# Paired loaded operands of 128 columns in a state chain, and a gate product moved behind the Gram products

**Profile.** How to read it: one execution, slowest core, us unless ns; L and a number is a source line. 1 busy time by engine, 2 the same in 40 slices (tenths; PEclk the granted TensorE clock), 3 DMA queues, 4 the chain that set the end, 5 groups by cost and what they waited for, 6 DMA issues and landing times.

```text
span 2914.6 us, 68057 instructions
## 1 busy us (share of the span) xinstructions
PE 2777.3 (95%) x27476; PEld 2168.5 (74%) x27476; DVE 1720.8 (59%) x4645; ACT 1258.9 (43%) x2898; POOL 254.6 (9%) x357
## 2 busy tenths in 40 slices
PE   6999999999999999998769999999999999999977
PEld 5777777788877777785458777777878877777753
DVE  2666666666666666665416666666656666666654
ACT  1454444444444444443215444444544554444432
POOL 0100011110110001100001100011101101011000
PEclk7999999999999999999769999999999999999997
DMA  9100000000000000000660000000000000000001
GB/s 373 67 24 17 24 17 24 24 16 24 24 24 21 19 17 23 24 16 17 211 238 17 24 18 22 16 24 24 22 18 24 24 24 16 24 16 23 16 18 33
DMA packets 51131, 119.98 MB, mean 41 GB/s; under 512 B 13296, under 2 KB 22640, under 8 KB 50544
## 3 DMA queue, kind: packets, MB, share of 16 engines
q1 hardware_dynamic: 50064, 114.37, 11.2%
q10 hardware_dynamic: 736, 0.87, 0.1%
HBM read 96.83 MB, written 18.41 MB: 40 GB/s over the span
## 4 chain that ended last, share of the span: by engine, by line
PE 72%; issue 15%; DVE 7%; DMA 2%; POOL 1%; SPq 1%; ACT 1%; POOLq 0%; DVEq 0%; ACTq 0%
PE G L457 26%; PE M L770 10%; PE G L452 7%; PE M L594 5%; PE M L448 4%; PE M L607 3%; PE G L463 2%; PE G L667 2%; PE M L452 2%; DMA RB<-in_w_mod 1%; PE G L448 1%; PE M L580 1%; PE M L646 1%; PE M L566 1%; PE M L677 1%
## 5 line engine op out<-in xcount | busy, mean ns | idle before, releaser
L457 PE MATMUL G<-hT,w_in 128*128 128x128 f32 x8192 | 1009.5, 280 | 3.3 <-issue 3.3
L457 PEld LDWEIGHTS G<-hT,w_in 128*128 128x128 f32 x8192 | 956.0, 193 | 55.7 <-issue 42.2
L770 PE MATMUL M<-w_out,yT 128*128 128x512 f32 x1024 | 453.0, 596 | 6.1 <-DVE yT L1513 6.1
L770 PEld LDWEIGHTS M<-w_out,yT 128*128 128x128 f32 x1024 | 193.4, 191 | 225.5 <-issue 223.9
L452 PE MATMUL G<-w_in,hT 128*128 128x512 f32 (+1 forms) x1024 | 290.7, 437 | 0.0
L452 PEld LDWEIGHTS G<-w_in,hT 128*128 128x128 f32 x1024 | 149.4, 191 | 94.0 <-issue 91.8
L1375 DVE TENSOR_TENSOR Q<-Q,M 64x256 f32<-64x256 f32 x320 | 133.8, 418 | 125.8 <-PE M L607 122.6
L594 PEld LDWEIGHTS M<-W 64*64 64x64 f32 x4608 | 147.5, 135 | 24.3 <-issue 24.3
L1162 POOL TENSOR_TENSOR RA<-RA,small 128x1024 f32<-128x1024 f32 x32 | 60.6, 1893 | 1200.7 <-DVE small L1427 1200.7
L594 PE MATMUL M<-W 64*64 64x64 f32 x4608 | 162.5, 219 | 0.0
L1035 ACT ACTIVATE RA<-RA,small 128x256 f32<-128x256 f32 x256 | 125.8, 492 | 0.0
(11 more groups left out here) (397 smaller groups left out, 4360.5 us busy)
## 6 DMA issues: line engine op xcount, KB each, us to landing
w_in<-in_w_in SPq DMA_DIRECT2D x8, 2048.0 KB, 16.5
RA<-in_w_mod SPq DMA_DIRECT2D x16, 512.0 KB, 7.1
W<-in_w_mod SPq DMA_DIRECT2D x16, 512.0 KB, 8.0
xa<-in_x_prompt SPq DMA_DIRECT2D x16, 512.0 KB, 3.4
w_out<-in_w_out SPq DMA_DIRECT2D x2, 4096.0 KB, 18.3
G<-in_x_prompt SPq DMA_DIRECT2D x16, 512.0 KB, 3.4
x_mid<-RA SPq DMA_DIRECT2D x16, 512.0 KB, 2.7
xa<-x_mid SPq DMA_DIRECT2D x16, 512.0 KB, 3.4
```

What stands on the lines that cost most here:

```text
L457: last = mm(out[0:width, :], Win[:, k, col:col + width], H[:, k, :], start=k == 0, stop=k == KC - 1)
L770: last = mm(o[:, :], yT[:, k, :], Wout[:, k, 512 * h:512 * h + 512], start=k == 0, stop=k == KC - 1)
```

**Starting point.**

- time, median of 3 runs (lowest, highest): 2918.71 us (2916.19, 2922.24)
- the profiled execution's own time: 2916.38 us
- its span: 2914.6 us
- mean granted TensorE clock: 0.968 of full speed
- TensorE matmul busy (instructions): 2777.3 us, 95% (27476)
- TensorE weight load busy: 2168.5 us, 74%
- VectorE busy: 1720.8 us, 59%
- ScalarE busy: 1258.9 us, 43%
- GpSimd busy: 254.6 us, 9%
- chain that ended last: PE 72%, issue 15%, DVE 7%, DMA 2%

**Computes.**

```python
def wkv_step(s, inp):
    r, w, k, v, kk, a = inp
    sa = jnp.einsum("bhvk,bhk->bhv", s, -kk)
    s = s * w[:, :, None, :] + sa[..., None] * (kk * a)[:, :, None, :] + v[..., None] * k[:, :, None, :]
    return s, jnp.einsum("bhvk,bhk->bhv", s, r)
...
    s_last, y = lax.scan(wkv_step, wkv0.astype(f32), seq)
...
    gr = jax.nn.sigmoid((jnp.einsum("btnd,nde->btne", ub, lp["lru_gate_a_w"]).reshape(bsz, t, C_WIDTH)
                         + lp["lru_gate_a_b"]).astype(f32))
    gi = jax.nn.sigmoid((jnp.einsum("btnd,nde->btne", ub, lp["lru_gate_x_w"]).reshape(bsz, t, C_WIDTH)
                         + lp["lru_gate_x_b"]).astype(f32))
```

**Change tried.**

- In the right side one matmul now loads 128 columns: kappa next to r, and likewise the two Gram blocks next to each other, so the same pass over the state (or over V) also writes the output's terms to the other half of the partitions. In the next state b is loaded next to the third Gram block. k alone stays 64 columns wide. The matmuls of `outputs` are gone, 24 per tile; `right_side` and `next_state` keep 16 each.
- The order of kappa and r is swapped in the upper half, so VectorE forms `kap` and `rti` in two operations each, and the masked Gram blocks `G24` in four instead of two; the output's statistics read the other halves.
- The gate product of group C with its wait for the convolution goes from before the Gram products to between the last two steps of the query projection. Its wait for `a_ready` is dropped there; the Gram products keep theirs.

```diff
-        kap, rti = KR[:, :, 0, :], KR[:, :, 1, :]
+        kap, rti = ([KR[r, :, w if i == 0 else 1 - w, :] for i, r in enumerate(half)] for w in range(2))
...
-        bkT = W2[:, 0:2, :].rearrange("p w (u c) -> p w u c", c=HD)
+        bG = W2[:, 0:2, :].rearrange("p a b -> p (a b)").rearrange("p (u w c) -> p u w c", w=2, c=CH)
+        btU, G3T = ([bG[r, :, w if i == 0 else 1 - w, :] for i, r in enumerate(half)] for w in range(2))
+        ktU = W2[:, 2, :].rearrange("p (u c) -> p u c", c=HD)
...
                     fill(G0, H, C_Q, 512, range(0, 6))
-                    pe.wait_ge(s["conv_ready"], DONE(n))
-                    pe.wait_ge(s["a_ready"], DONE(n))
-                    for k in range(4):
-                        last = mm(M2[:, P * k:P * k + P], gatew[:, k, :], lu[:, k % 2, :], start=True, stop=True)
-                    last.then_inc(s["lru_mm"], 1)
...
-                    fill(G0, H, C_Q, 512, range(6, KC)).then_inc(s["q_mm"], 1)
+                    fill(G0, H, C_Q, 512, range(6, 7))
+                    pe.wait_ge(s["conv_ready"], DONE(n))
+                    for k in range(4):
+                        last = mm(M2[:, P * k:P * k + P], gatew[:, k, :], lu[:, k % 2, :], start=True, stop=True)
+                    last.then_inc(s["lru_mm"], 1)
+                    fill(G0, H, C_Q, 512, range(7, KC)).then_inc(s["q_mm"], 1)
...
+                    def column(p, m):
+                        return 256 + HD * (NCH * p + m)
+
                     def right_side(m):
...
                             for r, o in zip(half, HB):
-                                mm(o[r, HD * p:HD * p + HD], kap[r, u, :], prev[r, p, :], start=True, stop=False)
+                                mm(o[:, c:c + HD], KR[r, u, :, :], prev[r, p, :], start=p == 0, stop=False,
+                                   skip_group_check=True)
                             for r, o in zip(half, HB):
-                                last = mm(o[r, HD * p:HD * p + HD], G24[r, u, 0, :], Vst[r, u, :], start=False, stop=True)
+                                last = mm(o[:, c:c + HD], G24[r, u, :, :], Vst[r, u, :], start=False, stop=True,
+                                          skip_group_check=True)
...
                             for r, o in zip(half, HB):
-                                mm(o[r, c], bkT[r, 0, u, :], Ub[r, p, :], start=True, stop=False)
+                                mm(o[:, c:c + HD], bG[r, u, :, :], Ub[r, p, :], start=False, stop=False,
+                                   skip_group_check=True)
                             for r, o in zip(half, HB):
-                                mm(o[r, c], bkT[r, 1, u, :], Vst[r, u, :], start=False, stop=True)
-
-                    def outputs(m):
...
+                                last = mm(o[r, c:c + HD], ktU[r, u, :], Vst[r, u, :], start=False, stop=True,
+                                          skip_group_check=True)
...
-                    next_state(0)
-                    outputs(0).then_inc(s["s_mm"], 1)
+                    next_state(0).then_inc(s["s_mm"], 1)
...
-                    tt(kap, v4(kkv), v4(Ex), ALU.mult)
+                    for i, r in enumerate(half):
+                        tt(kap[i], v4(kkv[r]), v4(Ex[r]), ALU.mult)
...
-                    tt(rti, v4(xsr), v4(Ep[:, :]), ALU.mult).then_inc(s["bd_ready"], 1)
+                    for i, r in enumerate(half):
+                        last = tt(rti[i], v4(xsr[r]), v4(Ep[r, :]), ALU.mult)
+                    last.then_inc(s["bd_ready"], 1)
...
-                    for r, m in zip(half, gram):
-                        last = tt(G24[r], m[upper], over(mask, 1, U), ALU.mult)
+                    for w, name in enumerate(("mst", "mit")):
+                        for i, (r, m) in enumerate(zip(half, gram)):
+                            k = w if i == 0 else 1 - w
+                            last = tt(G24[r, :, k, :], m[upper, :, k, :], over(con(name)[upper, upper], 1, U), ALU.mult)
```

More of the change, by code:

```diff
@@ L239, in program @@
         NW = W1[:, 0:2, :].rearrange("p w (u c) -> p w u c", c=CH)
-        kap, rti = KR[:, :, 0, :], KR[:, :, 1, :]
+        half = [slice(0, HD), slice(HD, P)]
+        kap, rti = ([KR[r, :, w if i == 0 else 1 - w, :] for i, r in enumerate(half)] for w in range(2))
         bti, kti = BK[:, :, 0, :], BK[:, :, 1, :]
-        half = [slice(0, HD), slice(HD, P)]
         av, kkv, kmod, tmp = (W2[:, k, :] for k in range(4))
-        bkT = W2[:, 0:2, :].rearrange("p w (u c) -> p w u c", c=HD)
+        bG = W2[:, 0:2, :].rearrange("p a b -> p (a b)").rearrange("p (u w c) -> p u w c", w=2, c=CH)
+        btU, G3T = ([bG[r, :, w if i == 0 else 1 - w, :] for i, r in enumerate(half)] for w in range(2))
+        ktU = W2[:, 2, :].rearrange("p (u c) -> p u c", c=HD)
         ytm = W2[:, 0, :].rearrange("p (u v) -> p u v", v=HD)
@@ L248, in program @@
         G24 = G[:, 0, :].rearrange("p (u w c) -> p u w c", u=U, w=2)
-        G3T = G[:, 1, 0:256].rearrange("p (u c) -> p u c", c=CH)
         xr = G[:, 0:2, :].rearrange("p a b -> p (a b)")
@@ L582, in tile @@
                     for u in range(U):
-                        for r, m in zip(half, (M0, M1)):
-                            last = mm(m[r, 256 + CH * u:256 + CH * u + CH], kap[r, u, :], bti[r, u, :], start=True,
+                        for i, (r, m) in enumerate(zip(half, (M0, M1))):
+                            last = mm(m[r, 256 + CH * u:256 + CH * u + CH], kap[i][:, u, :], bti[r, u, :], start=True,
                                       stop=True)
                     last.then_inc(s["gA_mm"], 1)
-                    fill(G0, H, C_Q, 512, range(6, KC)).then_inc(s["q_mm"], 1)
+                    fill(G0, H, C_Q, 512, range(6, 7))
[4 more added lines that the diff above has]
+                    fill(G0, H, C_Q, 512, range(7, KC)).then_inc(s["q_mm"], 1)
                     def squares(level):
@@ L674, in right_side @@
                         for p in range(PAIRS):
-                            u = NCH * p + m
+                            u, c = NCH * p + m, column(p, m)
                             for r, o in zip(half, HB):
-                                mm(o[r, HD * p:HD * p + HD], kap[r, u, :], prev[r, p, :], start=True, stop=False)
+                                mm(o[:, c:c + HD], KR[r, u, :, :], prev[r, p, :], start=p == 0, stop=False,
+                                   skip_group_check=True)
                             for r, o in zip(half, HB):
-                                last = mm(o[r, HD * p:HD * p + HD], G24[r, u, 0, :], Vst[r, u, :], start=False, stop=True)
+                                last = mm(o[:, c:c + HD], G24[r, u, :, :], Vst[r, u, :], start=False, stop=True,
+                                          skip_group_check=True)
                         last.then_inc(s["rh_mm"], 1)
@@ L695, in next_state @@
                         for p in range(PAIRS):
-                            u = NCH * p + m
-                            c = slice(P + HD * p, P + HD * p + HD)
+                            u, c = NCH * p + m, column(p, m)
                             for r, o in zip(half, HB):
-                                mm(o[r, c], bkT[r, 0, u, :], Ub[r, p, :], start=True, stop=False)
+                                mm(o[:, c:c + HD], bG[r, u, :, :], Ub[r, p, :], start=False, stop=False,
+                                   skip_group_check=True)
                             for r, o in zip(half, HB):
-                                mm(o[r, c], bkT[r, 1, u, :], Vst[r, u, :], start=False, stop=True)
-                    def outputs(m):
[L705 to L714, removed]
+                                last = mm(o[r, c:c + HD], ktU[r, u, :], Vst[r, u, :], start=False, stop=True,
+                                          skip_group_check=True)
                         return last
@@ L740, in tile @@
                     probs(1, M0, M1).then_inc(s["pT1_mm"], 1)
-                    next_state(1)
-                    outputs(1).then_inc(s["y_mm"], 1)
+                    next_state(1).then_inc(s["y_mm"], 1)
                     pe.wait_ge(s["pT0_act"], DONE(n))
@@ L1001, in tile @@
                     btm = M3[:, :].rearrange("p (u r c) -> p u r c", r=2, c=HD)
-                    for w in range(2):
-                        for r in range(2):
-                            last = A(bkT[half[r], w, :, :], btm[half[w], :, r, :], ACT.Copy)
+                    for r in range(2):
+                        A(btU[r], btm[half[0], :, r, :], ACT.Copy)
+                        last = A(ktU[half[r]], btm[half[1], :, r, :], ACT.Copy)
                     last.then_inc(s["bt_out"], 1)
@@ L1343, in tile @@
                     gram = [m[:, :].rearrange("p (u w c) -> p u w c", w=2, c=CH) for m in (M3, M4)]
-                    for r, m in zip(half, gram):
-                        tt(NW[r, 0], m[lower, :, 0, :], over(nstrict[lower, 0], 1, U), ALU.mult)
+                    for i, (r, m) in enumerate(zip(half, gram)):
```

(21 more changed lines are left out.)

**Estimate beforehand.** The prediction took TensorE to bound the kernel. Savings of 2 us in the state chain and 8 us from the gate product's move led to 2909 us, 8 times in 10 between 2878 and 2922 us.

**After the run.** The edit hardly moved the run time (+0.31%).

| | before | after |
|---|---|---|
| time, median of 10 runs each (lowest, highest) | 2919.69 us (2915.16, 2922.24) | 2928.64 us (2925.64, 2931.51) |
| ratio after to before, 95% interval | | 1.0031 (1.0022 to 1.0039) |
| span of the profiled execution | 2914.6 us | 2928.3 us |
| TensorE matmul instructions | 27476 | 25940 |
| TensorE matmul busy | 2777.3 us | 2800.0 us |

A forecast was written before the change was run, and what follows sets the result against it.

The forecast's parts named there:

- TensorE sets the time: Whole kernel: TensorE is busy for 95% of the span and takes its work in order, so it bounds the time.
- no wait is recorded around the chain: Around the state chain TensorE was said to run from one matmul to the next without a recorded wait.
- A pair of instructions that loads 128 columns costs 0.105 to 0.116 us: State chain: price of each new pair with 128 loaded columns, against about 58 ns with 64 loaded and 64 moving.
- The row of sixteen with 8 moving columns: Profile row behind the pair price: sixteen matmuls with 128-column loads need 1.95 us, some 115 ns each.
- The chain goes from 3.25 to 3.1 us per tile: State chain: 56 old pairs become 24 wide and 8 narrow; gain 0 to 0.25 us per tile, likeliest 0.07.
- The move of the gate product is worth 8 us: First stage: convolution waits of 10.2 us mostly covered, about 4 us in each of two layers, some tenths elsewhere.
- VectorE's additional 1.1 us per tile: VectorE's extra operand products and masked copies, expected ahead of waits with slack of one to two microseconds.
- The strongest way to slower: Rival: VectorE's added work lands on TensorE's waits in every tile, about 2944 us; slower in all had chance 0.14.

**Why the prediction was wrong.**

The change made the kernel 9 us slower (2919.69 to 2928.64 us) because the new state chain costs TensorE 0.75 us more in each of 32 tiles, 24 us, and the move of the gate product gives back only about 12 us. The two make 12 us; the time rose by 9 (interval 6 to 11), and between the two traced executions by 13.7. The main cause is the next state, where products with 128 and with 64 loaded columns now alternate: each change of the loaded width costs 0.145 us, 0.87 us per tile. The chain has 24 matmuls fewer per tile, but the wider loads take back nearly all of that, and the changes make it a loss. Per tile the bill is:

```
24 output matmuls gone, 0.70 us in each of two chunks                   -1.40 us
24 matmuls that load 128 columns: right side 2 x 0.43, b 2 x 0.22        +1.30 us
changes of the loaded width in the next state, 2 x 3 x 0.145             +0.87 us
sum                                                                     +0.77 us   (measured 0.75)
```

That the loss is in the chain is shown: with the move of the gate product alone the kernel took 2905.79 us, and with the chain on top 2928.64, 23 us more (21 us when each is measured against its own runs of the kernel before). The two kernels' traces differ by 24 us in the chain. The granted clock was 0.968 and 0.969, so it is not the clock. That the changes of width are the part that turns an even trade into a loss is shown as well. With the same products in the order b, b, k, k, which drops two of three changes, the next state took 0.97 us and not 1.26, and the kernel 2912.7 us. In the order b of one pair, k of the other and so on, which keeps the changes but puts no k right behind the b that wrote the same PSUM region, it took 1.26 us and the kernel 2929.46 us. With k's product replaced by a second one of 128 loaded columns, so that k's term is left out and no width changes inside the stage, it took 1.04 us and the kernel 2914.33 us, though more was loaded. A change of the loaded width is here always a change of the output partitions too, 128 or 64; no run takes the two apart.

Point by point:

- *TensorE sets the time, so what its chain takes is what the kernel takes.* Right: the chain is 0.76 us longer and the tile 0.75 us, and every other stage has the same length to 0.01 us, but for the twelve tiles that had waited for the convolution. That no wait is recorded around the chain is not quite so: the right side of each first chunk waits 0.2 us for VectorE, before (6.9 us over 32 tiles) as after (6.8 us).
- *A pair of instructions that loads 128 columns costs 0.105 to 0.116 us however few columns move, against 0.058 with 64.* Right: 0.112 us in the right side. (The row of sixteen with 8 moving columns counts instructions, so it is eight matmuls; the price per instruction stands.) With 32 instead of 64 columns moved there, the right side took 1.01 us against 1.04, so it is not the moving columns. The Trainium skill, "TensorE: Matmul & The Clock Gate", section "LDWEIGHTS (loading the stationary operand)", puts a load at its columns divided by 1.2 in ns, whatever the rows, which makes an estimate of 107 ns for 128 columns; the measured 112 ns, for two loads that run side by side in the two row halves, agree within 5%.
- *The chain goes from 3.25 to 3.1 us per tile.* This is the step that failed. The sum multiplied pairs by their price and took the next state to run through at that price. Measured by starts, right side and next state with outputs went from 3.84 (2 x 0.61 + 2 x 1.31) to 4.60 us (2 x 1.04 + 2 x 1.26). The priced part was right: gone outputs and wide loads make -0.10 us. (The sum as written gives -0.15 us per tile or 5 us; the forecast used 0.07 and 2 us.) Put at nothing were the changes between b with 128 loaded columns and k with 64, 0.87 us per tile or 28 us in the kernel.
- *The move of the gate product is worth 8 us, about 4 in each layer.* The size was too small and its place half wrong: alone it gave 11.7 us. Only the first layer begins with a wait, of 4.65 us; the twelve other waits, about 0.45 us each as idle time, went with tiles that were 0.7 to 1.0 us longer, 8.8 us in all. Why these tiles lost more than the recorded wait was not tested.
- *VectorE's additional 1.1 us per tile stays off TensorE's path.* Right, with one exception: VectorE is busy 39 us longer, 1.2 us per tile, and still every tile but the first of a layer takes 15.55 us up to the first squaring. In the very first tile the Gram products now wait 1.65 us for VectorE; with the gate product's move alone they did not. Whether the longer VectorE work or TensorE's earlier arrival makes that wait is open.
- *The strongest way to slower was VectorE's work, 2944 us.* It was not that; the way that came true, changes of the loaded width, was not among the rivals. The range ended at 2922 us.

The timeline before had a sign of what a change costs, at the two ends of the next state and outputs:

```profile
1018.49 0.28 PE L701 MATMUL M<-Vst,W 64*64 64x64 f32 x4
1018.61 0.28 PE L699 MATMUL M<-Ub,W 64*64 64x64 f32 x4
...
1019.42 0.28 PE L714 MATMUL M<-Vst,G 64*64 64x64 f32 x4
```

A group of four instructions there is followed by the next after 0.12 us (1018.49 to 1018.61). The first group, behind gate projections that load 128 columns, began at 1018.32 and took 0.17 us to the next; the last took 0.22 us to the next gate projections at 1019.64. The two ends so cost 0.15 us more than the price, about as much as one change measured later.

**What to carry to other kernels.**

Where the loads set the pace, matmuls are not to be counted but priced by what they load: here, with 64 moving columns, a pair with 128 loaded columns took 0.112 us and one with 64 took 0.058, so pairing operands side by side saves next to nothing unless it removes more loaded columns than it adds. Products of different loaded widths are to be grouped by width: each change cost 0.145 us here, two and a half pairs of 64 columns, and grouping alone took the changed kernel from 2928.64 to 2912.7 us. Before joining two changes into one, time the one that takes a wait away by itself: here it alone made the kernel 0.4% faster, and the other one hid it.

**What the runs showed of the hardware.**

A change of the loaded width cost TensorE 0.145 us. It is seen in the starts of the weight loads. In the timeline of the changed kernel, within the right side (all 128 columns wide) a group's first load starts 0.05 us ahead of its matmul, and 0.25 us before the modelled end of the group before (1094.92 and 0.44 us):

```profile
1095.11 0.34 PEld L684 LDWEIGHTS M<-Vst,G 64*128 64x128 f32 x4
1095.16 0.42 PE L684 MATMUL M<-Vst,G 64*128 64x64 f32 x4
```

In the next state, where the width changes, load and matmul start together, 0.37 us after the start of the group before them and 0.07 us before its modelled end:

```profile
1100.30 0.44 PE L704 MATMUL M<-Ub,W 64*128 64x64 f32 x4
...
1100.67 0.19 PEld L707 LDWEIGHTS M<-Vst,W 64*64 64x64 f32 x4
1100.67 0.33 PE L707 MATMUL M<-Vst,W 64*64 64x64 f32 x4
```

The Trainium skill, "TensorEngine Tiling (Array Packing)", section "Key Properties", says that changing the tiling mode, and not just the tile, drains TensorE. These runs agree with it as far as they go, and give a price: 0.145 us per change between tiles of 64x128 and 64x64, from 1.26 and 0.97 us. That a drain makes up those 0.145 us is not shown: the starts of the loads fit it, but the ends of matmuls are modelled, and no run changed a drain by itself. The two 64-row halves do run side by side with 128 output partitions: two loads of 64x128 took 0.112 us, as long as one load of 128x128 in the same trace (the gate projections' loads take 0.52 us for four and 1.86 us for sixteen, so 0.112 us each).
